# Wide up matmuls, four split slots and a finer norm order in a two-block transformer kernel

## The edit

- The convolving stage gets the wide up units of the other feed-forward stages: ScalarE copies the high-low half, VectorE adds it into `f_u`, and the taps read `f_u` from SBUF. The gate product of a unit is put into the turn of the next unit on VectorE.
- `whi` and `wlo` have four slots instead of three (`raw` keeps three), so a split waits for the unit four back. In the plain feed-forward stages the split comes ahead of the copy and the sum.
- `h_both` holds the high and the low part of one k tile side by side. All loops of the feed-forward stages are unrolled.
- At a norm the squares go by halves, the transposes of tile 1 are put between smaller parts of the last matmuls, the first two up units go k tile by k tile through both units, and one of the two weight splits in the norm moves ahead of it.
- The S5 phases are computed by VectorE (`s5_turns`) and two Sin activations on ScalarE, in place of GpSimd's doubling. Loads of constants move from GpSimd's queue to ScalarE's.

```diff
+SPLIT = 4
...
-        whi = sb("whi", [P, RING, UW], FR)
-        wlo = sb("wlo", [P, RING, UW], FR)
-
-        h_both = sb("h_both", [P, 2, KD, TOK], FR)
-        h_hi, h_lo = h_both[:, 0, :, :], h_both[:, 1, :, :]
+        whi = sb("whi", [P, SPLIT, UW], FR)
+        wlo = sb("wlo", [P, SPLIT, UW], FR)
+
+        h_both = sb("h_both", [P, KD, 2, TOK], FR)
+        h_hi, h_lo = h_both[:, :, 0, :], h_both[:, :, 1, :]
...
+        def split_act(act, s, l=None):
+
+            u = unit(s, l) + RING
+            act.wait_ge(S(f"raw_in{u % RING}"), (u // RING + 1) * 16)
+            if u >= SPLIT:
+                act.wait_ge(S("pe_done"), plan.unit_done(*owner(u - SPLIT)))
+            act.activation(whi[:, slot(u), :], raw[:, u % RING, :], ACT.Copy).then_inc(S("hi_done"), 1)
+
+        def split_dve(dve, s, l=None):
+
+            u = unit(s, l) + RING
+            dve.wait_ge(S("hi_done"), u + 1)
+            dve.tensor_tensor(wlo[:, slot(u), :], raw[:, u % RING, :], whi[:, slot(u), :].bitcast(F32), ALU.subtract)\
                .then_inc(S("lo_done"), 1)
 
...
-            pool.wait_ge(S("trig"), 2)
-            step(nc.gpsimd.memset(E_c[:, :, 0:1], 1.0))
-            step(nc.gpsimd.memset(E_s[:, :, 0:1], 0.0))
-            e, s = (cos48[:, 0:ST], sin48[:, 0:ST]), 1
-            while s < P:
-                if s == 16:
...
-            nc.gpsimd.tensor_scalar(e128n, e[1], -1.0, None, ALU.mult).then_inc(S("E_ready"), 1)
+            rsqrt(rsk, ssk, 8, "kx_msq", 1, "kx_rstd")
...
-            nc.gpsimd.dma_start(c2, c2_d).then_inc(S("c2_in"), 16)
...
-                nc.gpsimd.dma_start(lc[:, :], lc_d[l]).then_inc(S("lc_in"), 16)
...
+            def turn(t, ks, bank_of, per):
+
+                for j in ks:
+                    last = pe.transpose(bank_of(j), xs[:, t, j * P:(j + 1) * P], ident)
+                    if j % per == per - 1:
+                        fin(last)
+
+            def turn_1(half, n):
+                pe.wait_ge(S(f"xs_t1{'ab'[half]}"), n + 1)
+                turn(1, range(4 * half, 4 * half + 4), lambda j: big[:, 2 + half, (j % 4) * P:(j % 4 + 1) * P], 4)
...
+                turn(0, range(KD // 2), bank_of, 2)
+
+                pe.wait_ge(S("xs_t0b"), n + 1)
+                pe.wait_ge(S("h_lo"), splits(n) + KD)
+                turn(0, range(KD // 2, KD), bank_of, 2)
 
             def fm(k, l, out, moving, K, m, n=None):
 
...
-                part(3, 0, range(2))
-                norm_turn(1, after)
+                part(3, 0, range(1))
+                turn_1(0, after)
+                part(3, 0, range(1, 2))
+                turn_1(1, after)
                 fin(part(3, 0, range(2, 4)))
...
+                def up(k, par, i):
+
+                    unit_in(k, l)
+                    up_bank_free(par, i)
                     for half in range(2):
                         out = pairs[:, 2 * par + half, :]
                         for kk in range(KD):
                             hi, lo = w(k, l, (half * KD + kk) * P, P)
-                            both = out.rearrange("p (a t) -> p a t", a=2)
+                            both = h_both[:, kk, :, :].rearrange("p a t -> p (a t)")
                             if kk < KD - 1:
-                                pe.matmul(both, hi, h_both[:, :, kk, :], start=kk == 0, stop=False)
+                                pe.matmul(out, hi, both, start=kk == 0, stop=False)
                                 pe.matmul(out[:, 0:TOK], lo, h_hi[:, kk, :], start=False, stop=False)
                             else:
                                 pe.matmul(out[:, 0:TOK], lo, h_hi[:, kk, :], start=False, stop=False)
-                                last = pe.matmul(both, hi, h_both[:, :, kk, :], start=False, stop=True)
+                                last = pe.matmul(out, hi, both, start=False, stop=True)
                     fin(last)
...
+                def first_high(t, n):
+
+                    for kk in range(KD):
+                        pe.wait_ge(S("h_lo"), splits(n) + ((1 - t) * KD + kk + 1))
+                        for par in range(2):
+                            for half in range(2):
+                                out = pairs[:, 2 * par + half, :].rearrange("p (a t) -> p a t", a=2)
+                                pe.matmul(out[:, :, t * P:(t + 1) * P], w(k0 + par, l, (half * KD + kk) * P, P)[0],
+                                          h_both[:, kk, :, t * P:(t + 1) * P], start=t == 1 and kk == 0, stop=False)
+
...
-                    if tag != "f0":
-                        return up_wide(k, par, i, extra, m)
-                    place, used = ("p0", "p1")[par], (ua, ub)[par] + i
-                    if m is not None:
-                        used = m * 2 + used
-                    unit_in(k, l, extra)
-                    wait(pe, place + "_read", used)
-                    b = pb[place]
-                    fm(k, l, b[:, 0:TOK], hk, KD, 0, n)
-                    fin(fm(k, l, b[:, TOK:], hk, KD, 1))
-
...
+                pe.wait_ge(S("hi_done"), unit(k0 + 1, l) + 1)
+                up_bank_free(0, 0)
+                up_bank_free(1, 0)
+                first_high(1, n)
+                turn_0(n)
+                first_high(0, n)
+                first_low(k0, 0)
+                first_low(k0 + 1, 1)
+                for i in range(1, NI - 2):
+                    k = k0 + 3 * i - 1
+                    up(k, 0, i)
+                    up(k + 1, 1, i)
...
-                fin(down_part(k1 + 6, 0, 0, 2, stop=True))
+                down_part(k1 + 6, 0, 0, 2, parts=(0,))
                 if after is not None:
-                    norm_turn(1, after)
+                    turn_1(0, after)
+                fin(down_part(k1 + 6, 0, 0, 2, stop=True, parts=(1,)))
+                if after is not None:
+                    turn_1(1, after)
...
-            def ffn_evac(par, done, used, n):
+            def up_copy(par, done):
 
                 act.wait_ge(S("pe_done"), done)
                 copy(f_x[:, par, :, :], pairs[:, 2 * par:2 * par + 2, TOK:]).then_inc(S("up_low"), 1)
+
+            def ffn_silu(par, used, n):
 
                 wait(act, ("p0", "p1")[par] + "_read", used)
                 act.wait_ge(S("up_sum"), n)
                 act.activation(f_s[:, par, :], f_u[:, par, 0, :], ACT.Silu).then_inc(S("silu"), 1)
 
-            def conv_evac(par, f, done, used):
-
-                act.wait_ge(S("pe_done"), done)
+            def conv_first(par, f, used):
+
                 wait(act, ("p0", "p1")[par] + "_read", used)
+                act.wait_ge(S("up_sum"), f + 1)
                 for half in range(2):
                     a = C1["conv_w"][0] + 3 * (half * NF) + 2
                     bb = C1["conv_b"][0] + half * NF
-                    ins = act.activation(f_c4[:, par, half, :], pb[("p0", "p1")[par]][:, half * TOK:(half + 1) * TOK],
-                                         ACT.Identity, scale=c1[:, bass.ds(f * 3 + a, 1)],
-                                         bias=c1[:, bass.ds(f + bb, 1)])
...
+                def up(k, i, par):
 
                     done = plan.unit_done(k, l)
                     used = (ua if par == 0 else ub) + i
                     f = 2 * i + par
-                    if m is not None:
-                        done, used, f = m * 6 + done, m * 2 + used, m * 4 + f
                     if conv:
-                        conv_evac(par, f, done, used)
-                        split_act(act, k, l, m)
+                        up_copy(par, done)
+                        conv_first(par, f, used)
+                        split_act(act, k, l)
                         conv_silu(par, f + 1)
                     else:
-                        ffn_evac(par, done, used, s1 + (f + 1))
...
+                        split_act(act, k, l)
+                        up_copy(par, done)
+                        ffn_silu(par, used, s1 + (f + 1))
...
+                if u == 2:
+
+                    act.wait_ge(S("turns"), 1)
+                    act.activation(E_s, e_turn, ACT.Sin, scale=float(np.float32(TWO_PI)))
+                    step(act.activation(e_near, e_turn, ACT.Abs))
+                    act.activation(E_c, e_near, ACT.Sin, scale=-float(np.float32(TWO_PI)), bias=half_pi)\
+                       .then_inc(S("E_ready"), 1)
...
+                act.wait_ge(S("x_t1a"), n - 1)
+                squares(n, 1, 0, 512, 0)
                 act.wait_ge(S("x_t1"), n - 1)
-                squares(n, 1, 0, D, 0).then_inc(S("sq_t1"), 1)
-                if split is not None:
-                    split_act(act, split, last_l)
-                act.wait_ge(S("x_t0"), n - 1)
-                squares(n, 0, 0, 512, 1)
+                squares(n, 1, 512, 512, 3).then_inc(S("sq_t1"), 1)
 
...
+                squares(n, 0, 0, 512, 1)
                 place_read(act, last, last_l)
                 squares(n, 0, 512, 512, 2).then_inc(S("sq_t0"), 1)
                 if tag is None:
...
-                split_act(act, split + 1, last_l)
-
```

(113 more changed lines are left out.)

250 lines of the change are left out of this document (75 added, 175 removed).

## The computation

```python
# first block
h = rmsnorm(x, norm_mix_g)
c_q, c_kv, k_r, u_ssm, x_q, gate_logits = split_combined(h @ w_in)
...                                            # y_a (MLA), y_b (S5), y_c (cross)
x = x + merged @ w_out
h2 = rmsnorm(x, norm_ffn_g)
up = causal_dwconv(h2 @ w_up, conv_w, conv_b)  # width 3 along the tokens; w_up is 1024 x 5632
g_ff, v_ff = up[..., :D_FF], up[..., D_FF:]    # D_FF = 2816
x = x + (silu(g_ff) * v_ff) @ w_down
# second block, two layers
x = x + 0.5 * ((silu(h @ w1) * (h @ w3)) @ w2) # once before and once after the mixing stage
# S5: a = exp((lam_re + i lam_im) dt), s[t] = a s[t-1] + bu[t], y = Re(c s) + d u
```

## Where the time went without the edit

| | |
|---|---|
| time, median of 3 runs | 1712.85 us (1711.0 to 1713.1) |
| profiled execution, its time and its span | 1714.88 us, 1712.9 us |
| TensorE matmul busy | 1635.8 us (95%) |
| VectorE busy | 1138.7 us (66%) |
| ScalarE busy | 801.1 us (47%) |
| GpSimd busy | 109.8 us (6%) |
| chain of waits: TensorE, VectorE, GpSimd, ScalarE | 81%, 10%, 4%, 3% |

### One profiled run, no edit

The page is one execution under the profiler, slowest core; times in us unless marked ns, Lnnn a source line. Parts: engine busy times, 40 slices in busy tenths (PEclk is TensorE's granted clock), DMA queues, the critical chain, the costliest instruction groups (busy, mean ns, idle before and its releaser), DMA issues.

```text
span 1712.9 us, 25436 instructions
## 1 busy us (share of the span) xinstructions
PE 1635.8 (95%) x10088; PEld 1453.2 (85%) x10088; DVE 1138.7 (66%) x1463; ACT 801.1 (47%) x931; POOL 109.8 (6%) x124
## 2 busy tenths in 40 slices
PE   6899799989999999999999999999999999999998
PEld 4887678889998888888998888888888999988886
DVE  6779995767777666655456666666666555656665
ACT  6354234455455444455444544454445553445443
POOL 4900100000000000001000000000000020000000
PEclk9989898999999999999999999999999999999999
DMA  6422223354554455544344455545554544445552
GB/s 245 148 74 99 99 99 135 136 202 174 195 177 167 172 196 181 187 172 172 131 171 166 176 197 183 185 149 197 195 186 158 197 148 151 172 157 197 196 186 109
DMA packets 39606, 284.19 MB, mean 166 GB/s; under 512 B 4512, under 2 KB 4512, under 8 KB 5728
## 3 DMA queue, kind: packets, MB, share of 16 engines
q1 hardware_dynamic: 38864, 278.93, 45.3%
q0 software_dynamic: 384, 2.98, 0.5%
q10 hardware_dynamic: 272, 1.05, 0.2%
HBM read 281.89 MB, written 1.05 MB: 165 GB/s over the span
## 4 chain that ended last, share of the span: by engine, by line
PE 81%; DVE 10%; POOL 4%; ACT 3%; issue 2%; DMA 0%; POOLq 0%; DVEq 0%; ACTq 0%
PE pairs L782 15%; PE pairs L610 9%; PE pairs L611 9%; PE pairs L612 9%; PE pairs L783 8%; PE big L610 7%; PE big L611 7%; PE big L612 7%; PE pairs L798 2%; DVE ar L1660 2%; PE pairs L786 2%; DVE wlo L524 2%; PE pairs L785 1%; DVE h_both L1668 1%; PE pairs L806 1%
## 5 line engine op out<-in xcount | busy, mean ns | idle before, releaser
L524 DVE TENSOR_TENSOR wlo<-raw,whi 128x2048 fp32r<-128x2048 f32 x260 | 599.6, 2310 | 284.1 <-ACT whi L516 283.1
L516 ACT ACTIVATE whi<-raw 128x2048 fp32r<-128x2048 f32 x260 | 496.5, 1911 | 267.2 <-PE pairs L612 152.0
L782 PE MATMUL pairs<-h_both,whi 128*128 128x512 f32 x1120 | 401.5, 397 | 0.0
L610 PE MATMUL pairs<-h_both,whi 128*128 128x256 f32 x1160 | 335.7, 289 | 3.4 <-DVE wlo L524 1.8
L611 PE MATMUL pairs<-h_both,whi 128*128 128x256 f32 x1160 | 331.5, 286 | 0.0
L612 PE MATMUL pairs<-h_both,wlo 128*128 128x256 f32 x1160 | 331.1, 285 | 0.0
L783 PE MATMUL pairs<-h_both,wlo 128*128 128x256 f32 x1120 | 314.2, 281 | 0.0
L782 PEld LDWEIGHTS pairs<-h_both,whi 128*128 128x128 f32 x1120 | 210.7, 188 | 44.8
L610 PEld LDWEIGHTS pairs<-h_both,whi 128*128 128x128 f32 x1160 | 226.2, 195 | 12.1 <-issue 8.3
L611 PEld LDWEIGHTS pairs<-h_both,whi 128*128 128x128 f32 x1160 | 226.4, 195 | 0.4
L612 PEld LDWEIGHTS pairs<-h_both,wlo 128*128 128x128 f32 x1160 | 225.9, 195 | 0.0
(11 more groups left out here) (253 smaller groups left out, 2110.6 us busy)
## 6 DMA issues: line engine op xcount, KB each, us to landing
raw<-weights SPq DMA_DIRECT2D x263, 1024.0 KB, 4.8
ar<-consts POOLq DMA_DIRECT2D x1, 2112.0 KB, 8.1
ar<-mem ACTq DMA_DIRECT2D x1, 1024.0 KB, 6.8
x_rows<-x SPq DMA_DIRECT2D x1, 1024.0 KB, 10.5
out<-ar SPq DMA_DIRECT2D x2, 512.0 KB, 2.6
ar<-ssm_bc SPq DMA_DIRECT2D x1, 512.0 KB, 15.0
ar<-g_final POOLq DMA_DIRECT2D x1, 512.0 KB, 4.0
c<-consts SPq DMA_DIRECT2D x1, 504.5 KB, 4.3
```

The source lines that it names most:

```text
L516: act.activation(whi[:, r, :], raw[:, r, :], ACT.Copy).then_inc(S("hi_done"), 1)
L524: dve.tensor_tensor(wlo[:, r, :], raw[:, r, :], whi[:, r, :].bitcast(F32), ALU.subtract)\
L610: pe.matmul(out, s[0], m[0], start=start, stop=False)
L782: pe.matmul(both, hi, h_both[:, :, kk, :], start=kk == 0, stop=False)
```

## Measured

Faster: a run takes 1.6% less time than it did.

The changed kernel takes 1686.57 us as the median of 4 runs (1680.35 to 1686.88), the kernel before 1712.97 us beside it (1711.0 to 1714.81): a ratio of 0.9837 with a 95% interval of 0.9812 to 0.9863. The forecast was 1698 us, so the gain is 26 us (28 us by the ratio) in place of 15 us, and the time lies 0.6 us above the lower end of the range, 1686 us.

The account below looks back on a forecast made before the run. The prediction took TensorE to set the pace nearly everywhere. Convolving stage minus 6 us, start minus 6 us, norms minus 3 us and constant loads and unrolling nothing summed to minus 15 us: 1698 us, range 1686 to 1709.

Parts of the forecast that it names:

- The norms, forecast at minus 3 us: At the norms TensorE waits 6.3 us in 12 pieces for split activations; finer order and fourth slot save about half.
- The convolving stage, forecast at minus 6 us: Wide units worth about 7 us, 1 us back for smaller matmuls, 4.10 us TensorE idle at the norm partly filled.
- minus 7 us for these: Convolving stage: wide units worth about 7 us, from 167.0 us between first and last evacuation against 159.8 us next stage.
- 1 us back at the start of the stage: Convolving stage: its first two units go through more and smaller matmuls, estimated to cost 1 us.
- The start, forecast at minus 6 us: At the start, VectorE's 9.4 us wait for GpSimd and GpSimd's slowing of VectorE go; VectorE bounds the S5 scans.
- the 8 us of new work: At the start: about 8 us of new VectorE work, coming earlier together with two Sin passes.
- the strongest slower case: VectorE's kept waits stretch eight three-unit turns by 1.5 us each, early work starves TensorE: about 1722 us; slower 0.06.
- The fourth slot, forecast as a part of the norms: At the norms: with the finer order, the fourth slot saves about half of TensorE's 6.3 us of waits, minus 3 us.

## Review

### Why the forecast had the sign right and the size wrong

**The main cause.** The kernel got 27.8 us shorter in the profiled executions, and 21.0 us of that lie in the second block: in its four plain feed-forward stages, those without the convolution (15.3 us), and its two mixing stages (5.7 us), which run the same matmuls as before. They are won at the norms, the borders of two stages, where TensorE ran out of ready matmuls. With the first two up units of a stage run one after the other again, in place of k tile by k tile through both, and the finer chain of the norm undone as well (the squares by halves, the transposes between smaller matmul parts, one weight split moved ahead), everything else of the change kept, 18.8 of these 21.0 us were lost again, and the kernel took 1702.75 us at a ratio of 0.9957 to the kernel before, in place of 0.9837. Alone, undoing the order of the units cost the plain stages 5.9 us, and undoing the chain cost them 6.5 us and the mixing stages 4.8 us. Which piece of the chain carries how much was not separated.

**The norms, forecast at minus 3 us, are the step that failed.** The term was half of the 6.3 us that the list of TensorE's waits had for the split activations, and the plain and mixing stages gave 21.0 us. That list holds only idle time behind a named semaphore. It doesn't hold the matmuls that follow at a halved clock and count as busy: in the kernel before, the granted clock fell to 0.50 (1.2 of 2.4 GHz) behind the norm ahead of each of the five feed-forward stages, at the first plain one after TensorE had been idle for 1.25 of 3 us, and 1.7 us were lost each time. Nor does it hold the whole delay of the start: the third up unit of a stage, the first that is wide, started 17.6 us after the stage before ended, and 13.3 us after the change. The price of a norm should have been read as that distance against the matmuls in it. The first two units hold 32 high matmuls for each tile and 32 low ones, and each 32 take 4.0 us at full pace in the changed kernel; with 1 us for the transposes that is 13 us. So by this estimate some 4.5 us a stage stood there to be won, four times in the plain stages alone.

**The clock is a part of the cause, and not needed for most of it.** The five falls add up to 8.5 us before, 6.8 us of it in the plain stages, and to none after. But with the order of the units and the chain both undone the clock fell behind one norm only, and the plain stages were 14.0 us longer all the same; so some 12 us of these, and the 4.8 us of the mixing stages, behind whose norms the clock stayed at 1.00 in these kernels, are waits and late starts. It is in part chance that 14.0 us comes so near to the 15.3 us won: only one of four falls came back, while the part of the plain stages behind their third up unit, 694 us before and 696 us in the changed kernel, stayed at 696 us. In that kernel the same waits of 0.77 and 0.47 us stood at the norm with the fall and at one without. The Trainium skill, in TensorE: Matmul & The Clock Gate, section "What's actually happening", says that the hardware judges TensorE's activity in windows that run freely and don't start with the kernel, and the trace agrees in so far as equal waits came once with a fall (the third unit at 18.1 us) and once without (16.8 us). With either part undone alone the clock stayed at 1.00 behind all norms in the one execution that was profiled of each. Why the falls were gone behind four of five norms with both undone was not found.

**The convolving stage, forecast at minus 6 us, became 4.9 us shorter, but not through its wide units.** The forecast had minus 7 us for these and 1 us back at the start of the stage. The 7 us were the difference of two distances, from the first evacuation of a unit to the last, in this stage (167.0 us) and in the next one, which was wide already (159.8 us). But the first evacuation lay 6.4 us ahead of the start of the third unit in the one (368.9 and 375.3 us) and 1.9 us in the other (568.3 and 570.2 us), so 4.5 us of the difference came from the order of the first two units. The pace did improve, from 0.359 to 0.352 us from the start of one weight tile's matmuls to the next, which is some 2.4 us in 20 units of 16 tiles.

At its start the stage gained what the forecast's sum left out: the third unit starts 12.9 us after the stage before, and started 19.1 us after it. Of these 6.2 us, some 3.7 us are the 4.10 us that TensorE stood idle at this norm, of which 0.45 us are left, 1.7 us are the fall of the clock behind it, and 0.7 us a wait for a gate. The 1 us for smaller matmuls is in no run: the first two units hold 96 matmuls of 256 columns before and after.

From there to its end the stage takes 178.6 us and took 177.3 us, in spite of the better pace. TensorE now waits 1.26 us for a gate ahead of the first down unit, 1.29 us for a weight split in the tail and 1.32 us at the transposes of the norm, where the kernel before had one wait of 0.70 us for a gate. In the tail the last gate and three splits in a row keep VectorE busy, and the norm's first residual sum stands behind them. This is VectorE's timeline there:

```profile
532.47 6.69 DVE L523 TENSOR_TENSOR wlo<-raw,whi 128x2048 fp32r<-128x2048 f32 x3
539.08 1.28 DVE L1627 SCALAR_TENSOR_TENSOR x_rows<-big,x_rows 128x512 f32<-128x512 f32 x2
```

The sum is the second line (the records overlap a little). What is left of the difference, about half a microsecond, was not resolved. With 18 of the 22 units narrow again (three 256-column matmuls for each weight tile, the gate product in the unit's own turn) the stage took 195.0 us, 3.5 us more than wide, with 3.2 us of waits for gates. With all units from the third on narrow it took 7.6 us more, but 6.0 us of that was a wait that only this mixture has.

**The start, forecast at minus 6 us, gave 1.9 us up to the end of the first block's mixing.** The 9.4 us that VectorE waited for GpSimd in one piece are gone, as forecast. But the new work for the S5 phases stands in VectorE's queue ahead of a weight split that TensorE needs. These are the last lines of the phases and the split in VectorE's timeline, and what TensorE did:

```profile
40.73 2.29 DVE L1619 TENSOR_TENSOR ar<-ar 128x2048 f32<-128x2048 f32 x1
43.05 1.23 DVE L1624 TENSOR_SCALAR ar<-ar 128x2048 f32<-128x2048 f32 x1
44.19 2.29 DVE L523 TENSOR_TENSOR wlo<-raw,whi 128x2048 fp32r<-128x2048 f32 x1
```

```profile
46.53 0.80 PE L580 MATMUL pairs<-whi,b_hi 128*128 128x512 f32 x1 [5.95 <-DVE wlo L523]
```

The split that ran at 35.80 us in the kernel before runs at 44.19 us, and TensorE waits 5.95 us for it, with its clock at 0.69 in the mean from 40 to 50 us, where it was 0.99. The forecast counted the 8 us of new work and placed them in idle time; the order of the queue put them on the path. Not all of the 5.95 us is new, as TensorE had waited 4.82 us for VectorE a little later, and 2.27 us of that are left: its transposes behind both waits start at 56.37 us, and started at 50.74 us. These 5.6 us were won back in the scans, for the transposes that ran at 103.81 us now run at 101.88 us. Whether the phases behind the split would win some of the 5.6 us was not tried. The gain itself varies: three kernels with the same code up to there needed 352.1 to 353.6 us, and the changed kernel 354.3 us, so against the one profile of the kernel before, 356.2 us, the start gave 1.9 to 4.1 us.

**Of the strongest slower case one half came.** It had VectorE keep 4 us of waits in each three units and so stretch the convolving stage, while the new early work starves TensorE at the start. The second came as the 5.95 us above, and the start got shorter in spite of it. The first did not. With the gate one unit later its idle time ahead of the taps fell from 17.1 to 0.9 us in 74 us, and 9.7 us ahead of the sum took its place; from 366 to 530 us TensorE waited once, 1.3 us for a gate. The 1722 us of that case don't add up from its parts either: eight turns of 1.5 us are 12 us, and the start was left without a price.

**The fourth slot, forecast as a part of the norms, is what the earlier weight split stands on.** With three slots for the split weights, nothing else altered, the kernel took 1769.34 us, 3.3% more than before the change: the split that was moved ahead of the norm then waits for a unit that TensorE is still at, 7.60 us at the norm behind the convolving stage, VectorE waits for that split with the norm's residual sums behind it in its queue, and the transposes at the norms waited up to 7.1 us. What three slots cost with both splits back inside the norm was not tried. The Trainium skill, in TensorE: Matmul & The Clock Gate, section "Architectural detail: the array is 16× 32×32, not 1× 128×128", calls ScalarE's and VectorE's queues strictly first in, first out. The trace agrees with it at both places on VectorE: the residual sums behind the waiting split, and the split behind the phases.

### What to carry to other kernels

At the border of two stages, read the distance from the last matmul of one to the steady pace of the next, and set it against the matmuls in it at full pace: waits of under a microsecond each, matmuls at a halved clock and delays behind them are in no list of waits. Feed the engine there in the order in which the operands arrive, with the work of several units interleaved. Before work is moved to an in-order engine with idle time, look which instruction stands behind it in that engine's queue and who needs it.

### What the hardware showed that was not expected

- The granted clock fell to 0.50 behind one norm and not behind another of the same execution, with the same waits of 0.77 and 0.47 us ahead (the changed kernel with the order of the first units and the chain of the norm undone).
- Small copies on VectorE were slowed more than splits while GpSimd worked. A 64x256 copy took 1.14 and 1.03 us while GpSimd built the phases, and 0.28 us in the changed kernel, where GpSimd was idle; two splits took 6.63 us together, and 4.68 us. The copy and its three neighbours start 1.06 to 1.18 us apart, and GpSimd's products beside them 1.06 us apart, so in that stretch the two engines go one for one. The Trainium skill, in GPSIMD Engine Reference, section "1. Specifications", lists GpSimd's SBUF interfaces as shared with VectorE, with contention for VectorE instructions in a two-port mode or with two inputs in SBUF. The splits have two such inputs, and their 6.63 and 4.68 us agree; in which mode the copies ran no row shows. These are the first copies, of VectorE before and after:

```profile
60.45 1.14 DVE L1876 COPY s5c<-ar 64x256 f32<-64x256 f32 x1
```

```profile
63.96 0.28 DVE L1835 COPY s5c<-ar 64x256 f32<-64x256 f32 x1
```
